# Weight slots by the running pack number, MLP splits ahead of the chunks, paired output on two queues

**Trace summary.** One profiled execution on the slowest core, in us unless ns is written; L12 is line 12 of the kernel. 1 busy time (PEld: TensorE's weight loads), 2 busy tenths in 40 slices (PEclk: granted clock), 3 DMA queues, 4 the chain that ended last, 5 costly groups with the idle time before them and its releaser, 6 DMA issues.

```text
span 1199.5 us, 15304 instructions
## 1 busy us (share of the span) xinstructions
PE 1161.3 (97%) x5566; PEld 973.9 (81%) x5566; DVE 559.8 (47%) x760; ACT 569.7 (47%) x834; POOL 572.2 (48%) x292
## 2 busy tenths in 40 slices
PE   7999998989999999999999999899999999999996
PEld 5888887878888888888888889687888888888885
DVE  7756677766222222222455666768642222222225
ACT  5778887444233223133446878855331422322421
POOL 3535563574434444444644645447554444444450
PEclk9999998999999999999999999999999999999998
DMA  5212110322332323322221211112332232232322
GB/s 185 73 51 70 37 36 19 105 87 90 108 101 90 105 87 105 97 96 88 92 84 53 71 36 55 51 36 71 123 106 99 95 97 97 87 105 87 105 71 71
DMA packets 30153, 99.63 MB, mean 83 GB/s; under 512 B 3728, under 2 KB 5776, under 8 KB 30096
## 3 DMA queue, kind: packets, MB, share of 16 engines
q1 hardware_dynamic: 29664, 98.33, 24.7%
q10 hardware_dynamic: 432, 0.55, 0.1%
HBM read 96.77 MB, written 2.10 MB: 82 GB/s over the span
## 4 chain that ended last, share of the span: by engine, by line
PE 83%; ACT 4%; DVE 3%; issue 2%; POOL 2%; POOLq 2%; DMA 1%; DVEq 1%; SPq 0%; ACTq 0%
PE DW L418 23%; PE DW L420 23%; PE DW L419 23%; POOL w L905 2%; PE Z L563 2%; PE Z L570 2%; PE Z L552 1%; DMA raw<-in_weights 1%; PE DW L508 1%; PE O L582 1%; POOLq L913 1%; PE Z L418 1%; PE Z L420 1%; PE Z L419 1%; PE O L532 1%
## 5 line engine op out<-in xcount | busy, mean ns | idle before, releaser
L905 POOL TENSOR_TENSOR w<-raw,w 128x1024 fp32r<-128x1024 f32 x178 | 431.8, 2427 | 384.3 <-ACT w L675 380.0
L675 ACT ACTIVATE w<-raw 128x1024 fp32r<-128x1024 f32 x177 | 185.8, 1052 | 216.9 <-PE DW L420 195.6
L418 PE MATMUL DW<-xm,w 128*128 128x512 f32 x512 | 201.0, 393 | 5.1 <-POOL w L905 5.1
L420 PE MATMUL DW<-xm,w 128*128 128x512 f32 x512 | 199.9, 390 | 0.0
L419 PE MATMUL DW<-xm,w 128*128 128x512 f32 x512 | 199.8, 390 | 0.0
L418 PE MATMUL DW<-stage,w 128*128 128x512 f32 x512 | 199.5, 390 | 0.0
L420 PE MATMUL DW<-stage,w 128*128 128x512 f32 x512 | 199.2, 389 | 0.0
L419 PE MATMUL DW<-stage,w 128*128 128x512 f32 x512 | 199.2, 389 | 0.0
L1224 DVE TENSOR_TENSOR kf<-o 128x512 f32<-128x512 f32 x64 | 65.2, 1019 | 196.7 <-ACT o L856 196.5
L1240 DVE TENSOR_TENSOR DW<-DW,probs 128x512 f32<-128x512 f32 x62 | 43.4, 699 | 222.9 <-PE DW L420 222.9
L418 PE MATMUL DW<-xa,w 128*128 128x512 f32 x296 | 119.9, 405 | 7.8 <-DVE xa L1013 7.8
(11 more groups left out here) (216 smaller groups left out, 1644.5 us busy)
## 6 DMA issues: line engine op xcount, KB each, us to landing
raw<-in_weights SPq DMA_DIRECT2D x179, 512.0 KB, 3.3
out_x<-x SPq DMA_DIRECT2D x16, 128.0 KB, 1.9
x<-in_x SPq DMA_DIRECT2D x6, 256.0 KB, 6.3
raw<-in_weights SPq DMA_DIRECT2D x2, 256.0 KB, 4.8
x<-in_x ACTq DMA_DIRECT2D x2, 256.0 KB, 5.4
work<-in_positions SPq DMA_DIRECT2D x1, 256.0 KB, 6.8
gains<-in_gains ACTq DMA_DIRECT2D x1, 28.0 KB, 3.9
inv_freq<-in_inv_freq SPq DMA_DIRECT2D x1, 0.5 KB, 7.1
```

Source lines behind the costliest of these rows:

```text
L418: pe.matmul(bank, w[:, slot, 0, k], rhs[:, 0, c], start=start, stop=False)
L420: mm = pe.matmul(bank, w[:, slot, 1, k], rhs[:, 0, c], start=False, stop=stop)
L675: act.activation(w[:, slot_of(at_layer), 0], raw[:, p % 2], ACT.Identity).then_inc(w_hi, 1)
L905: pool.tensor_tensor(w[:, slot, 1], raw[:, p % 2], w[:, slot, 0].bitcast(F32), ALU.subtract).then_inc(w_ready, 1)
```

**Starting point.**

| | before |
|---|---|
| median of 3 runs | 1202.79 us (1201.45 to 1959.26) |
| the profiled execution | 1201.39 us, its span 1199.5 us |
| PE busy | 1161.3 us, 97% of the span |
| PEld / DVE / ACT / POOL busy | 973.9 / 559.8 / 569.7 / 572.2 us |
| chain that ended last | PE 83%, ACT 4%, DVE 3%, issue 2%, POOL 2%, POOLq 2%, DMA 1% |
| DMA | 99.63 MB, mean 83 GB/s |
| mean granted TensorE clock | 0.989 |

**Reference program.**

```python
for l in range(2):
    h = rmsnorm(x, attn_norm[l])
    q, k, v, qw, kw, vw = split(h @ w_in[l])                  # 1024 -> 2304
    sb = stick_breaking(q, k, v)                              # 8 heads
    sw = window_attention(rope(qw), rope(kw), vw, sinks[l])   # 8 query, 2 kv heads
    x = x + concat(rmsnorm(sb, sb_norm[l]), rmsnorm(sw, swa_norm[l])) @ w_out[l]
    h = rmsnorm(x, mlp_norm[l])
    x = x + square(relu(h @ w_up[l])) @ w_down[l]             # 1024 -> 4096 -> 1024
out = rmsnorm(x, final_norm)
```

**Modification.** A pack's slot is now its running number over both layers modulo 4; before, packs of the MLP were shifted by two, so that packs 26 and 27 of a layer used the slots of packs 24 and 25. The first packs of the MLP are split earlier among the eight chunks ahead of it. At the end ScalarE multiplies chunks 0 to 5 by the final gain as they come, VectorE multiplies them by the norm in pairs, and the output is stored by pairs of chunks, six on SyncE's queue and two on ScalarE's.

```diff
+STORES = [[(0, c) for c in range(0, KC, 2)] + [(1, 0), (1, 4)], [(1, 2), (1, 6)]]
-SPLIT_AT = {0: MLP_AT - 1, 6: MLP_AT, 7: MLP_AT + 1}
+SPLIT_AT = {0: (MLP_AT - 1, MLP_AT), 2: (MLP_AT + 1,), 4: (MLP_AT + 2,)}
 def slot_of(p):
-    return (p if p < MLP_AT else p + 2) % SPLIT_SLOTS
+    return p % SPLIT_SLOTS
 def free_after(p):
-    if p >= MLP_AT + AHEAD:
-        return MLP_TILE + p - SPLIT_SLOTS - MLP_AT
-    return last_tile(max(q for q in range(p - 1, p - 3 * SPLIT_SLOTS, -1)
-                         if slot_of(q if q >= 0 else q + PACKS) == slot_of(p)))
+    return last_tile(p - SPLIT_SLOTS)
...
# every use of a slot:
-                slot = slot_of(p)
+                slot = slot_of(l * PACKS + p)
...
# SyncE
-            for h in range(2):
-                for c in range(KC):
-                    sp_.wait_ge(y_ready, h * KC + c + 1)
-                    sp_.dma_start(out_dram[:, c, columns[h]], x[:, c, columns[h]]).then_inc(out_stored, 16)
-            sp_.wait_ge(out_stored, 2 * 16 * KC)
+            for h, c in STORES[0]:
+                sp_.wait_ge(y_ready, h * KC + c + 2)
+                sp_.dma_start(out_dram[:, c:c + 2, columns[h]], x[:, c:c + 2, columns[h]]).then_inc(out_stored, 16)
+            sp_.wait_ge(out_stored, 16 * KC)
...
# ScalarE, ahead of the MLP
                 for d in range(KC):
-                    if d in SPLIT_AT:
-                        split(l, SPLIT_AT[d])
+                    for p in SPLIT_AT.get(d, ()):
+                        split(l, p)
                     chunk_hi(xm, l * 2 * KC + d, d, gain_of(l, 2 * KC + d))
                     chunk_square(2 * l + 1, d)
-                split(l, MLP_AT + 2)
...
# ScalarE, down tiles of the last quarter
                             chunk_square(2 * l + 2, d)
+                            if l + 1 == DEPTH:
+                                act.drain()
+                                act.activation(x[:, d], x[:, d], ACT.Identity, scale=gain_of(DEPTH, d)).then_inc(gained, 1)
...
# ScalarE, at the end
+            for h, c in STORES[1]:
+                act.wait_ge(y_ready, h * KC + c + 2)
+                act.dma_start(out_dram[:, c:c + 2, columns[h]], x[:, c:c + 2, columns[h]]).then_inc(out_stored, 16)
...
# GpSimd, ahead of the MLP
                 for d in range(KC):
-                    if d in SPLIT_AT:
-                        split(l * PACKS + SPLIT_AT[d], SPLIT_AT[d])
+                    for p in SPLIT_AT.get(d, ()):
+                        split(l, p)
                     add_squares(2 * l + 1, d)
-                split(l * PACKS + MLP_AT + 2, MLP_AT + 2)
...
# VectorE, at the end
-            def closing_scale(h, chunks):
-                for c in chunks:
-                    dve.scalar_tensor_tensor(x[:, c, columns[h]], x[:, c, columns[h]], gain_of(DEPTH, c),
-                                             rms_a[:, columns[h]], ALU.mult, ALU.mult).then_inc(y_ready, 1)
+            def closing_scale(h, c):
+                rms = rms_a[:, columns[h]]
+                if c in CLOSING:
+                    dve.scalar_tensor_tensor(x[:, c, columns[h]], x[:, c, columns[h]], gain_of(DEPTH, c), rms,
+                                             ALU.mult, ALU.mult).then_inc(y_ready, 1)
+                else:
+                    both = x[:, c:c + 2, columns[h]]
+                    dve.tensor_tensor(both, both, rms.unsqueeze(1).to_broadcast([P, 2, HALF]), ALU.mult).then_inc(y_ready, 2)
...
-            closing_scale(0, range(0, 4))
+            dve.wait_ge(gained, KC - len(CLOSING))
+            closing_scale(0, 0)
+            closing_scale(0, 2)
             closing_mean(1)
-            closing_scale(0, range(4, 6))
+            closing_scale(0, 4)
             closing_refine(1)
-            closing_scale(0, range(6, KC))
-            closing_scale(1, range(KC))
+            closing_scale(0, KC - 2)
+            closing_scale(0, KC - 1)
+            for c in (0, 2, 4, KC - 2, KC - 1):
+                closing_scale(1, c)
```

More of the change, by code:

```diff
@@ L343, in build @@
             "positions_loaded", "sinks_loaded", "gains_loaded", "out_stored"))
-        raw_half, w_half_hi, w_half = map(sem, ("raw_half", "w_half_hi", "w_half"))
+        raw_half, w_half_hi, w_half, gained = map(sem, ("raw_half", "w_half_hi", "w_half", "gained"))
         tile_done, half_done, vt_done, w_full, z_full, zx_full, o_full = map(sem, (
@@ L402, in _, with products @@
                 sp_.wait_ge(raw_in[n], PACKS // 2 * DEPTH * 16)
-            for h in range(2):
-                for c in range(KC):
-                    sp_.wait_ge(y_ready, h * KC + c + 1)
-                    sp_.dma_start(out_dram[:, c, columns[h]], x[:, c, columns[h]]).then_inc(out_stored, 16)
-            sp_.wait_ge(out_stored, 2 * 16 * KC)
+            for h, c in STORES[0]:
+                sp_.wait_ge(y_ready, h * KC + c + 2)
+                sp_.dma_start(out_dram[:, c:c + 2, columns[h]], x[:, c:c + 2, columns[h]]).then_inc(out_stored, 16)
+            sp_.wait_ge(out_stored, 16 * KC)
         @block.tensor
         def _(pe):
-            def products(p, bank, rhs, chunks, at0, first, last, ready=None):
-                slot = slot_of(p)
+            def products(slot, bank, rhs, chunks, at0, first, last, ready=None):
                 for i, c in enumerate(chunks):
@@ L452, in _ @@
                             pe.wait_ge(d_drained, l * DENSE + n - 4 + 3)
-                        products(n, tile_bank[n], xa, range(KC // 2), 0, True, False, ready if n == 0 else None)
+                        products(slot_of(l * PACKS + n), tile_bank[n], xa, range(KC // 2), 0, True, False, ready if n == 0 else None)
                     elif step == "U":
@@ L458, in _ @@
                             pe.wait_ge(w_ready, 1)
-                        products(n, tile_bank[n], xa, range(KC // 2, KC), KC // 2, False, True,
+                        products(slot_of(l * PACKS + n), tile_bank[n], xa, range(KC // 2, KC), KC // 2, False, True,
                                  ready if n == 0 else None).then_inc(tile_done, 1)
@@ L595, in _ @@
                             pe.wait_ge(d_drained, l * DENSE + tile - len(swa_bank) + 3)
-                        products(p, swa_bank[n % len(swa_bank)], mix_swa, range(PAIRS), n % 2 * PAIRS, True, True
+                        products(slot_of(l * PACKS + p), swa_bank[n % len(swa_bank)], mix_swa, range(PAIRS), n % 2 * PAIRS, True, True
                                  ).then_inc(tile_done, 1)
@@ L604, in _ @@
                         pe.wait_ge(d_drained, l * DENSE + tile - len(sb_bank) + 3)
-                    products(p, sb_bank[d % len(sb_bank)], mix_sb, range(PAIRS), d % 2 * PAIRS, True, True,
+                    products(slot_of(l * PACKS + p), sb_bank[d % len(sb_bank)], mix_sb, range(PAIRS), d % 2 * PAIRS, True, True,
                              ready if d == 0 else None).then_inc(tile_done, 1)
@@ L613, in quarter @@
                         take(l, p, tile, q)
-                        products(p, D[:, (tile + 1) % 2], xm, range(KC), 0, True, True, ready if first and c == 0 else None
+                        products(slot_of(l * PACKS + p), D[:, (tile + 1) % 2], xm, range(KC), 0, True, True, ready if first and c == 0 else None
                                  ).then_inc(tile_done, 1)
@@ L624, in quarter @@
                         take(l, p, tile, q)
-                        products(p, D[:, (tile + 1) % 2], u, range(KC), 0, True, True, ready if d == 0 else None
+                        products(slot_of(l * PACKS + p), D[:, (tile + 1) % 2], u, range(KC), 0, True, True, ready if d == 0 else None
                                  ).then_inc(tile_done, 1)
@@ L639, in closing_products @@
                 p = MLP_AT + KC + CLOSING[i]
+                slot = slot_of((DEPTH - 1) * PACKS + p)
                 if h == 0:
@@ L643, in closing_products @@
                     for a, b in ((0, 0), (0, 1), (1, 0)):
-                        mm = pe.matmul(closing_bank[h][i], w[:, slot_of(p), a, k], u[:, b, k, columns[h]],
+                        mm = pe.matmul(closing_bank[h][i], w[:, slot, a, k], u[:, b, k, columns[h]],
                                        start=k == a == b == 0, stop=k == KC - 1 and a == 1)
@@ L674, in split @@
                 act.wait_ge(tile_done, l * DENSE + free + 1 + CREDIT)
-                act.activation(w[:, slot_of(at_layer), 0], raw[:, p % 2], ACT.Identity).then_inc(w_hi, 1)
+                act.activation(w[:, slot_of(l * PACKS + p), 0], raw[:, p % 2], ACT.Identity).then_inc(w_hi, 1)
             def norm_exp(use, width, dst, sums=W[:, 0, :]):
@@ L897, in _, with split @@
             closing_exp(1)
+            for h, c in STORES[1]:
+                act.wait_ge(y_ready, h * KC + c + 2)
+                act.dma_start(out_dram[:, c:c + 2, columns[h]], x[:, c:c + 2, columns[h]]).then_inc(out_stored, 16)
         @block.gpsimd
         def _(pool):
-            def split(n, p):
-                pool.wait_ge(w_hi, n + 1)
-                slot = slot_of(p)
```

(20 more changed lines are left out.)

**Effect.** Change in run time: -0.19%.

| | before | after |
|---|---|---|
| median of 20 runs each | 1201.49 us (1199.7 to 1959.26) | 1198.76 us (1197.64 to 1201.06) |
| ratio, 95% interval | | 0.9981 (0.9975 to 0.9987) |
| the profiled execution's span | 1199.5 us | 1196.7 us |
| PE / DVE / ACT / POOL busy | 1161.3 / 559.8 / 569.7 / 572.2 us | 1160.0 / 553.4 / 574.5 / 573.7 us |
| TensorE's waits at the two MLP entries | 3.13 and 1.94 us | 1.91 and 2.74 us |

One of the 20 executions of the kernel before took 1959.26 us; the ratio compares the fast ones alone.

What follows compares the result with a forecast made beforehand. The prediction took TensorE, busy for 97% of the span, to bound the kernel. Its terms, 5.1 + 1.8 - 1.0 + 0.7 = 6.6 us gained, gave 1196.2 us, range 1192.8 to 1200.0.

Steps and rivals of the forecast that it cites:

- The old waits go, 5.1 us: At both MLP entries, TensorE's waits for pack 26's low half, 3.13 and 1.94 us, should vanish: 5.1 us gained.
- About 1 us is given back, in layer 0 alone: In layer 0, GpSimd's splits among VectorE's chunks hold xm low halves; about 1 us new waiting for a bank or last chunks.
- The way to the other side: Earlier splits delay ScalarE and VectorE, up to 2 us per chunk, eight chunks, two layers; about 1225 us; called "unlikely".
- The clock behind layer 0's entry, 1.8 us: Behind layer 0's MLP entry, 1.8 us more gained if the gap shrinks enough for the granted clock to hold.
- The ending, 0.7 us: In the tail, paired scalings give about 0.3 us, as much again before, with stores on two queues: 0.7 us in all.

**Why the prediction was wrong.**

The forecast was 6.6 us of gain in four terms: 5.1 for two waits of TensorE that go, 1.8 for the clock behind one of them, 0.7 for the ending, less 1.0 given back. The measured gain was 2.3 us. The main cause: the two TensorE waits for pack 26, 3.13 and 1.94 us, did go, but moving the splits of packs 26 to 28 earlier put GpSimd's low-half operations beside VectorE's xm low halves (the low halves of the chunks that the MLP reads), which end only about 0.55 us behind GpSimd's operation (2.39 and 2.77 us in layer 1, where a free one takes 0.75). VectorE then added the seventh stick-breaking tile to x late, and TensorE, which needs that bank for its first MLP tile, waited 1.91 and 2.74 us. With GpSimd's three low halves cut to an eighth, both waits fell to 0.25 us and the kernel took 1193.34 us; with ScalarE's part cut instead it took 1199.38, like the changed kernel's 1198.76. With packs 27 and 28 split at the seventh and eighth chunk instead of the third and fifth, and all of the work done, it took 1194.03 us.

- **The old waits go, 5.1 us: right.** No matmul waits for pack 26's low half any more. (Its new slot comes free four tiles earlier, with the second stick-breaking tile, and not five.)
- **About 1 us is given back, in layer 0 alone: the step that failed.** The forecast said that where GpSimd is busy VectorE's low halves are held, and that TensorE would wait about 1 us more for a bank or a chunk. The mechanism was right and its price mis-sized: 4.65 us of new waiting instead of 1. The row it came from showed a hold of 1.4 us over two operations, the first caught by the last 0.7 us of a GpSimd low half and the second by the short addition of squares behind it. A whole low half of a pack occupies GpSimd for 2.4 us, and a VectorE operation that comes early in it is held nearly throughout: 2.39 and 2.77 us instead of 0.75 in layer 1. Layer 1 had no part in the term. VectorE there had waited for TensorE before, but that slack was only about 1.2 us (the seventh tile was added by 832.18, TensorE free at 833.41), against 4.3 us of holds over five low halves, 0.2 of which were there before; 4.1 - 1.2 = 2.9 us, and 2.74 were measured. In layer 0 there was next to no slack, and 1.9 us of new holds became 1.91 us of waiting. The count could have been made ahead of time: each split's new place against each low half.
- **The way to the other side.** The forecast's strongest rival was this same mechanism at full size: ScalarE waiting for raw packs and VectorE held at every chunk, with about 1225 us. (Its own figures, 2 us at each of 16 chunks on top of 1202.79, give 1235.) Both parts happened in a small way: in layer 1 ScalarE waited 1.67 and 0.81 us for raw packs 26 and 27, and the holds were 2.1 us in layer 0 and 4.3 in layer 1. It was put aside because these engines idle about 1 us per chunk, but a low half of 2.4 us does not fit into 1 us.
- **The clock behind layer 0's entry, 1.8 us: not gained in the profiled execution.** It was forecast on condition that the gap shrink enough, and the model for it was one execution, in which the clock had held behind the 1.94 us gap of layer 1. The gap shrank to 1.91 us, and the granted clock was 0.57 over the next 4 us, as it had been 0.58. In the kernel with ScalarE's part cut, the same gap (1.89 us) was followed by a clock of 1.00; with the new ending alone, layer 1's gap of 1.95 us was followed by 0.60. So the fall comes in some executions and not in others. Where it came behind the changed kernel's layer 0 entry, 12 matmuls took 4.41 us instead of 2.82, so the price of 1.8 us was nearly right (1.6 measured), and it was the condition that failed. Where the gap was 0.25 us the fall did not come, and that kernel's four runs lie within 0.4 us, those of the kernel with packs 27 and 28 split later within 0.3, while the changed kernel's 20 spread over 3.4 us. The ten runs with the ending alone lie by their mean granted clock: 1198.8 and 1199.0 us at 0.993, 1200.0 to 1200.6 at 0.989 to 0.990, 1201.9 to 1202.2 at 0.988. The changed kernel's own runs do not (1197.9 and 1201.1 us, both at 0.989). That the fall explains their spread is likely and was not shown.
- **The ending, 0.7 us: right in sum, partly by luck.** It measured 0.69 us in the changed kernel's trace and 0.67 with the ending alone. The forecast had about 0.3 us behind the second norm, as much ahead of it, and little for the stores; measured were 0.58, 0.20 and a loss of 0.09. Four of the ten scalings stayed single, and not five.
- **What stays open.** The waits (5.07 before, 4.65 after) and the ending make 0.42 + 0.69 = 1.1 us of the gain. The two profiled executions differ by 1.7 us more, and 1.37 of that lies ahead of the layer 0 entry: 0.31 in the first loads, and most of the rest around 190 us, where a stretch of half clock fell into TensorE's idle time sooner (granted clock 0.50 from 188 to 192 us, against 0.77 before). Nothing of the change acts there. The kernel with ScalarE's part cut has the changed kernel's code up to that point, and its stretch came as late as before (0.50 from 192 to 196 us, TensorE busy); TensorE was free for the MLP at 247.48 us there, against 246.53 in the changed kernel and 247.90 before. So this part is chance of the single execution. Of the 2.3 us between the runs the waits and the ending explain 1.1; whether the rest is a clock that falls less often behind the shorter gap is not settled.

**What to carry to other kernels.**

When work is moved earlier to end a wait, lay its new place against what the engines beside it do there, operation by operation, and take the full length of the moved operation as the price of each hold. Do it for each stage by itself: slack seen as a short wait (0.37 us there, 1.2 us in all) does not cover several holds. Here only the first pack had to come early; the two behind it were not needed until 5 and 11 us into the MLP, and splitting them at the seventh and eighth chunk was worth 4.7 us, twice what the whole change had brought. And a clock that held behind a gap in one execution is one draw: look at several before its return is counted as gain.

**What the runs showed of the hardware.**

A VectorE operation of 128x512 with both inputs in SBUF that starts while GpSimd works on SBUF ends about 0.55 us behind GpSimd's operation: 820.32 against 819.76 and 824.60 against 824.05 in the changed kernel, and 817.69 against 817.15 with packs 27 and 28 split later. One that reads PSUM keeps its 0.69 us (the one from 824.52 on, under GpSimd's addition from 824.01 to 825.75). GpSimd is stretched too, where VectorE was first (a low half 2.63 instead of 2.40 us). The Trainium skill, "SBUF — State Buffer", section "Who interferes with whom", says that a VectorE instruction with two SBUF inputs contends with a GpSimd instruction that reads SBUF, and that the second one to issue is blocked until the first has finished. The traces agree, with the numbers above.

A gap of 1.9 us on TensorE was followed by half clock in one execution and by full clock in another, at the same place of nearly the same program; one of 2.74 us in layer 1 was followed by full clock. In layer 1 a gap of 1.94 us was followed by full clock in the kernel before and by a granted clock of 0.60 in the kernel with the new ending alone. Behind one such fall 12 matmuls took 4.41 us instead of 2.82.
